# Expert gate and up weights dealt to partitions in runs of eight rows

**Trace summary.** How to read it: one execution, slowest core, us unless ns; L and a number is a source line. 1 busy time by engine, 2 the same in 40 slices (tenths; PEclk the granted TensorE clock), 3 DMA queues, 4 the chain that set the end, 5 groups by cost and what they waited for, 6 DMA issues and landing times.

```text
span 1713.4 us, 20827 instructions
## 1 busy us (share of the span) xinstructions
PE 1532.3 (89%) x7971; PEld 1287.4 (75%) x7971; DVE 1282.4 (75%) x1620; ACT 1113.8 (65%) x1331; POOL 53.7 (3%) x88
## 2 busy tenths in 40 slices
PE   7999968999997999977999996888998779999976
PEld 5788846888885788865788885777886658888855
DVE  4756476999996576456999998457555669999963
ACT  4444427999994544534999995346453349999952
POOL 4000000000001000000000000000000000000000
PEclk9999988999998999998999998888988889999988
DMA  9345344999996446433999997433333439999950
GB/s 329 141 162 191 122 167 170 392 392 393 392 397 240 157 148 211 134 134 129 379 392 394 394 393 264 141 122 129 126 123 111 165 135 383 389 394 395 392 221 25
DMA packets 176691, 422.73 MB, mean 247 GB/s; under 512 B 7052, under 2 KB 7216, under 8 KB 176576
## 3 DMA queue, kind: packets, MB, share of 16 engines
q1 hardware_dynamic: 172400, 407.92, 65.2%
q0 software_dynamic: 4176, 13.30, 2.4%
HBM read 420.15 MB, written 1.05 MB: 246 GB/s over the span
## 4 chain that ended last, share of the span: by engine, by line
PE 58%; issue 22%; DVE 14%; ACT 4%; DMA 1%; DVEq 0%; POOL 0%; POOLq 0%; ACTq 0%
PE ps L927 9%; DVE w_low L1622 8%; PE ps L664 5%; PE ps L953 4%; PE ps L665 4%; PE ps L669 4%; PE ps L758 3%; PE ps L765 3%; PE ps L759 3%; PE ps L711 3%; PE ps L712 3%; PE ps L716 3%; PE ps L964 2%; ACT w_high L1312 2%; PE ps L936 2%
## 5 line engine op out<-in xcount | busy, mean ns | idle before, releaser
L1622 DVE TENSOR_TENSOR w_low<-raw,w_high 128x1024 fp32r<-128x1024 f32 x588 | 694.3, 1222 | 290.1 <-ACT w_high L1312 287.0
L1312 ACT ACTIVATE w_high<-raw 128x1024 fp32r<-128x1024 f32 x588 | 599.0, 1056 | 337.9 <-PE ps L669 123.4
L953 PE MATMUL ps<-w_high,hT 128*128 128x512 f32 x384 | 155.3, 404 | 0.5
L953 PE MATMUL ps<-w_low,hT 128*128 128x512 f32 x384 | 154.3, 402 | 0.0
L927 PE MATMUL ps<-w_high,x_odd 128*128 128x512 f32 x384 | 152.3, 397 | 0.0
L927 PE MATMUL ps<-w_low,x_odd 128*128 128x512 f32 x384 | 150.1, 391 | 0.0
L664 PE MATMUL ps<-w_high,act_high 128*128 128x512 f32 x272 | 111.6, 410 | 6.1 <-DVE w_low L1622 3.6
L1622 DVE TENSOR_TENSOR w_low<-work,w_high 128x1024 fp32r<-128x1024 f32 x96 | 113.1, 1221 | 0.0
L665 PE MATMUL ps<-w_low,act_high 128*128 128x512 f32 x272 | 109.0, 401 | 0.0
L1622 DVE TENSOR_TENSOR w_low<-x_res,w_high 128x1024 fp32r<-128x1024 f32 x90 | 106.1, 1222 | 0.0
L669 PE MATMUL ps<-w_high,act_low 128*128 128x512 f32 x272 | 104.3, 396 | 0.0
(11 more groups left out here) (362 smaller groups left out, 3073.1 us busy)
## 6 DMA issues: line engine op xcount, KB each, us to landing
raw<-in_w_up SPq DMA_DIRECT2D x96, 1024.0 KB, 8.7
raw<-in_w_gate SPq DMA_DIRECT2D x51, 1024.0 KB, 8.9
raw<-in_w_down SPq DMA_DIRECT2D x48, 1024.0 KB, 8.5
work<-in_w_gate SPq DMA_DIRECT2D x45, 1024.0 KB, 8.7
x_res<-in_w_down SPq DMA_DIRECT2D x45, 1024.0 KB, 8.2
raw<-in_w_in SPq DMA_DIRECT2D x44, 1024.0 KB, 5.9
raw<-in_w_out SPq DMA_DIRECT2D x12, 1024.0 KB, 4.9
raw<-in_wk_x SPq DMA_DIRECT2D x8, 1024.0 KB, 5.2
```

The costliest lines, as they stand in the source:

```text
L953: i = pe.matmul(YS[:, b, :], hT[:, k, :], weights(u, 512 * b, 512 * b + 512)[half_w], start=(k + half_w == 0), stop=(k + half_w == FC))
L1312: A(split_unit(n)[0], raw_unit(n), ACT.Copy).then_inc(high_ready, 1)
L1622: V.tensor_tensor(split_unit(n)[1], raw_unit(n), split_unit(n)[0].bitcast(F32), ALU.subtract).then_inc(low_ready, 1)
```

**Old kernel.**

| | before |
|---|---|
| median of three runs | 1711.97 us |
| the profiled execution's own time | 1715.11 us |
| its span in the trace | 1713.4 us |
| TensorE matmul busy | 1532.3 us (89%) |
| VectorE busy | 1282.4 us (75%) |
| ScalarE busy | 1113.8 us (65%) |
| DMA, mean over the span | 247 GB/s |
| DMA packets: all; under 8 KB | 176691; 176576 |
| a 1 MB gate tile into `raw`, issue to landing | 8.9 us (median) |
| a 1 MB down tile into `raw`, issue to landing | 8.5 us (median) |

**Computes.**

```python
def grouped_moe(x, w_router, b_router, w_gate, w_up, w_down):
    xt = x.reshape(B * S, D)
    scores = jax.nn.softmax((xt @ w_router + b_router), axis=-1)
    ...   # the best group of four experts, then its two best: gate (256 x 16)
    y = jnp.zeros_like(xt)
    for e in range(N_EXPERTS):                                  # 16
        h = jax.nn.silu(xt @ w_gate[e]) * (xt @ w_up[e])        # 1024 -> 512, twice
        y = y + gate[:, e:e + 1] * (h @ w_down[e])              # 512 -> 1024
```

**Modification.** A gate or up matrix has 1024 rows of 512 floats (2 KB). Before, partition p held rows p, 128 + p, 256 + p, ...; after, it holds rows 8p to 8p + 7, so that each half tile is four neighbouring rows, 8 KB in one piece of HBM. The contraction index of the two products is thereby regrouped, and what is multiplied with them must follow: the tokens' parts are stored regrouped (a read with a step of eight floats, a dense write, one instruction for each 128 tokens), the tiles turned for the router read their source with the same step, and the router's weight rows are dealt out in the same way. The down matrices are loaded as before.

```diff
+        def run_halves(w):
+            c = w.shape[0] // P // 2
+            return [w.rearrange("(p c) n -> p c n", p=P)[:, c * j:c * j + c, :] for j in range(2)]
...
-                stream.extend(halves(gate[e]) + halves(up[e]))
+                stream.extend(run_halves(gate[e]) + run_halves(up[e]))
...
+        by_runs = lambda v: v.rearrange("p t (q c) -> p t c q", c=KC)
+        by_chunks = lambda v: v.rearrange("p t (c q) -> p t c q", c=KC)
...
-                    src = w.rearrange("(c p) n -> p c n", p=P)[:, :, k0:k0 + k]
+                    routes = c0 == N_R or c0 >= N_RE
+                    src = w.rearrange("(p c) n -> p c n" if routes else "(c p) n -> p c n", p=P)[:, :, k0:k0 + k]
...
-            def turn_tiles(src, names, ready=None, before=0):
+            def turn_tiles(src, names, ready=None, before=0, runs=False):
...
-                        i = pe.transpose(dst[:, c, :], src[:, t, c * P:c * P + P], ident[:])
+                        some = src[:, t, :].rearrange("p (q c) -> p c q", c=KC)[:, c, :] if runs else src[:, t, c * P:c * P + P]
+                        i = pe.transpose(dst[:, c, :], some, ident[:])
...
-                turn_tiles(x, (L + "x2T0", L + "x2T1"), S["normed"], TT * (3 * l + 1))
+                turn_tiles(x, (L + "x2T0", L + "x2T1"), S["normed"], TT * (3 * l + 1), runs=True)
...
-            turn_tiles(h_tok, ("2.x1T0", "2.x1T1"), S["normed"], TT * (3 * DEPTH + 2))
+            turn_tiles(h_tok, ("2.x1T0", "2.x1T1"), S["normed"], TT * (3 * DEPTH + 2), runs=True)
...
             def tokens_high(src):
-                A(x_tok[0], src, ACT.Copy).then_inc(S["tok_high"], 1)
+                for t in range(TT):
+                    i = A(by_chunks(x_tok[0])[:, t], by_runs(src)[:, t], ACT.Copy)
+                i.then_inc(S["tok_high"], 1)
...
             def tokens_low(src, scale, m):
                 dve.wait_ge(S["tok_high"], m + 1)
-                V.tensor_tensor(x_tok[1], src, x_tok[0].bitcast(F32), ALU.subtract).then_inc(S["tok_low"], 1)
+                for t in range(TT):
+                    i = V.tensor_tensor(by_chunks(x_tok[1])[:, t], by_runs(src)[:, t], by_chunks(x_tok[0])[:, t].bitcast(F32), ALU.subtract)
+                i.then_inc(S["tok_low"], 1)
```

**After the run.** New time over old: 1.0066, so slower.

| | before | after |
|---|---|---|
| median, five runs each | 1711.97 us (1707.04 to 1714.69) | 1723.44 us (1718.07 to 1728.45) |
| ratio after / before | | 1.0066, 95% interval 1.0046 to 1.0087 |
| span of the profiled execution | 1713.4 us | 1726.5 us |
| DMA packets, all | 176691 | 102963 |
| packets under 8 KB | 176576 | 78272 |

A forecast was written before the change was run, and what follows sets the result against it. It took TensorE and VectorE (busy over 99%) and DMA (share 1.04) as full in mid expert stage. Removal 0 us, stores 1 us: 1712 + 1, with half a microsecond for scatter 1713.5 us, between 1707 and 1726.

The forecast's parts named there:

- likeliest case: Whole kernel: strided store reads add only about 1 us in all, time within 0.2% at 1713.5 us, chance 0.46.
- the larger packets bring nothing: Three expert stages: loads already land in time, so larger packets remove 0 us, at most 2.
- some 770 us: Length given to the three expert stages together, the part of the span the change acts on.
- the turned tiles cost the same: Tiles turned for the router, ahead of the expert stages: turning them costs the same as before.
- the stores lie on the path: High store (1.90 us, ScalarE) and low store (2.29 us, VectorE) stand one behind the other, ahead of residual and routing.
- the size of what was added to the stores: Tokens' two stores, each split into two instructions with a stepped read: about 0.3 us a stage, 1 us in all.
- if only the fixed cost of an instruction is added: Tokens' two stores: the split adds an estimated 0.1 to 0.2 us per instruction, about 0.3 us a stage.
- The alternative that it named: Tokens' two stores at half speed: 1.9 and 2.3 us more a stage, 12.6 in all, about 1725 us; slower had 0.38.
- a penalty on each access to a new 16-byte line: SBUF reads: the skill says each new 16-byte line pays a penalty; the prediction said nothing in its rows shows it.

**Why the prediction was right in its range and wrong in its likeliest case.**

**The main cause.** The kernel lost 11.5 us (1711.97 to 1723.44) because the tokens' two stores now read floats 32 bytes apart, which doubles the time per float on ScalarE and makes it 1.6 times as long on VectorE, and the two stores run one behind the other, ahead of each of the three expert stages, on the path that sets the end. An instruction of 128x1024 took 2.11 us instead of 1.05 (dense) on ScalarE and 1.99 instead of 1.22 on VectorE. Between the tiles turned for the router and the residual behind the stores, the trace of the changed kernel has 3.91, 4.01 and 3.75 us more than that of the kernel before in the three layers, 11.67 us in all. With the stores dense again and all else of the change kept, the kernel took 1709.82 us, a ratio of 1.0013 (0.9992 to 1.0034) to the kernel before; with the stores alone put into the kernel before it took 1724.51 us, a ratio of 1.0095 (1.0060 to 1.0129).

**Right: the larger packets bring nothing.** The prediction reasoned that TensorE and VectorE were busy for over 99% of the middle of each expert stage and that ScalarE had no wait for an expert tile there (it looked at the first stage; the traces show none in the other two either), so loads that land sooner would only stand in their buffers. (It put the three stages at some 770 us; 275 + 270 + 252 is 797, on which nothing in its sum hangs.) A gate tile landed 7.7 us after its issue instead of 8.9, packets fell from 176691 to 102963, and the second layer's expert stage took 274.18 us instead of 273.95. With the new loads and dense stores the kernel was at most 0.08% faster than before, by the interval of its ratio. The DMA engines' share of 1.04 looked like a limit; here it went with transfers under way all the time, and with no wait for an expert tile.

**Right: the turned tiles cost the same.** The tokens that TensorE turns for the router are now read with the same step of 32 bytes. Eight transposes of the first layer take 1.96 us in the chain before and after. The prediction gave no reason for this, and no row of the kernel before showed a transpose with a step, so it was a guess that came true.

**Right: the stores lie on the path.** They stood in the chain of the first two layers one behind the other, and what was added to them in all three, 11.67 us by the traces, arrived at the end: the medians lie 11.5 us apart.

**Wrong: the size of what was added to the stores.** The step that failed is "if only the fixed cost of an instruction is added, an estimate of 0.1 to 0.2 us each", 0.3 us a stage, 1 us in all. No row of the kernel before showed that fixed cost; it turned out smaller: with dense reads two instructions take 1.99 us on ScalarE where one took 1.90, and 2.36 on VectorE where one took 2.29, 0.16 us a stage. But the likeliest case priced the read with a step like a dense one, for which no row stood. The alternative that it named, half speed for floats 32 bytes apart, 12.6 us in all and 1725 us, is what happened, a little less than in full: the stretch with the two stores grew by 3.9 us a stage, not 4.2, since VectorE did not fall to half speed (in the first layer ScalarE's store grew from 1.90 to 4.03 us, VectorE's from 2.29 to 3.98). The forecast of 1713.5 us was 9.9 us short, and the largest chance, 0.46, stood on a time within 0.2%, against 0.38 for the slower one that came. The range of 1707 to 1726 us held only since it reached as far as that alternative, not by the sum.

**The page that bore on it.** The prediction cited the Trainium skill, "SBUF — State Buffer", under "Door 1: The DMA port swizzle", for a penalty on each access to a new 16-byte line, and set it aside as not shown. By that section a dense float read shares its line with three neighbours and at least two hits to a line are needed. The runs agree, but for a tenth on ScalarE at the step of 8 bytes: on ScalarE and VectorE, the pair of instructions of a store took 1.99 and 2.36 us dense, 2.18 and 2.36 us with two floats to a line (a step of 8 bytes), and 3.99 and 3.86 us with one float to a line (16 bytes). What was measured is the stair between 8 and 16 bytes; that the line is its cause was not tested in another way.

**What to carry to other kernels.**

Before a layout is changed to make transfers longer, look for an instruction that waits for a transfer; where the consumers are full, a sooner landing was worth nothing that could be measured here, with the DMA engines at a share of 1.04. The regrouping had its price elsewhere: a float32 read with a step of 16 to 64 bytes took about twice the dense time on ScalarE, and 1.6 to 1.7 times on VectorE, where one of two operands was read so. Put such a read where the reader does not feel it (TensorE's transposes took the step of 32 bytes for nothing) or off the chain. When a term of a sum hangs on a form that no row shows, give the dear price its full weight in the forecast instead of the cheap one.

**What the runs showed of the hardware that was not expected.**

The time of a read with a step is a stair, not a slope: for 128x2048 floats in two instructions ScalarE took 1.99, 2.18, 3.99, 4.04 and 3.83 us and VectorE 2.36, 2.36, 3.86, 3.93 and 3.68 us at steps of 4, 8, 16, 32 and 64 bytes. VectorE read only one of its two operands with the step. The widest step was slightly cheaper than the two before it on both engines, and in the same layer too (3.83 beside 4.04 us and 3.68 beside 3.93); why was not tried.

With 8 KB runs the DMA rate from one microsecond to the next swings more in the trace. Between 400 and 440 us it lay between 238 and 451 GB/s, where the kernel before lay between 348 and 414, though the mean is 388 beside 391 GB/s; none of ScalarE's waits between 261 and 540 us is for a load.
